# Modulation in column quarters, and the first dense products with the inner index outside over five tiles

## What was changed

Each block of 512 columns of w_ada is handled in two halves of 256 (h = 0, 1), so there are eight units of 1 MB, and the modulation is ready in four steps, each for two column blocks of h (k = 0 and 1, then 2 and 3, 4 and 5, 6 and 7). Units come in that order from memory, interleaved with the weight chunks; the first four have two semaphores each and the last four have one. The number of rows that TensorE multiplies is set for each unit (`PE_ROWS`). The dense products of the first tiles take k in the outer loop over tiles 0 to 4 as the modulation comes in (k = 0, 1 and k = 2, 3 over tiles 0 to 3, tile 4 joining with k = 0 to 3), and tile 5 is made last, in one go. Column blocks 4 to 7 of x are all transposed into bank 3, one after the other, where they used banks 7 and 6 in turn.

The diff, cut to its core:

```diff
-    MOD_ORDER = (0, 2, 1, 3)
-    PE_ROWS = {0: 3, 2: 4, 1: 2, 3: 3}
+    UNITS = ((0, 0), (2, 0), (0, 1), (2, 1), (1, 0), (3, 0), (1, 1), (3, 1))
+    PE_ROWS = (4, 4, 6, 4, 2, 3, 2, 3)
     GATE_SUMS = [("w_in", BC + 1), ("w_in", CG + 2)]
-    X_BANK = (0, 1, 2, 3, 7, 6, 7, 6)
+    X_BANK = (0, 1, 2, 3, 3, 3, 3, 3)
...
-            def ada_load(b):
+            def ada_load(u):
+                b, h = UNITS[u]
                 both = ada[:, 2 * b:2 * b + 2, :].rearrange("p q (k n) -> p (q k) n", k=4)
-                for i, (k0, k1) in enumerate(((0, 4), (4, 6), (6, 8))):
-                    sp.dma_start(both[:, k0:k1, :], wa[:, k0:k1, b * SEQ:(b + 1) * SEQ]).then_inc(s_ada[b][i], 16)
+                n_ = KT // len(s_ada[u])
+                for i, landed in enumerate(s_ada[u]):
+                    sp.dma_start(both[:, i * n_:(i + 1) * n_, h * 256:(h + 1) * 256],
+                                 wa[:, i * n_:(i + 1) * n_, b * SEQ + h * 256:b * SEQ + (h + 1) * 256]).then_inc(landed, 16)
 
             ada_load(0)
-            ada_load(2)
+            ada_load(1)
             src, (a, b) = chunk_src(0)
             first = raw[:, 0, 0:a * b].rearrange("p (a b) -> p a b", a=a)
             sp.dma_start(first[:, 0:4, :], src[:, 0:4, :]).then_inc(s_raw0, 16)
             sp.dma_start(first[:, 4:8, :], src[:, 4:8, :]).then_inc(raw_in[0], 16)
             chunk_load(1)
-            ada_load(1)
+            ada_load(2)
+            ada_load(3)
             chunk_load(2)
-            ada_load(3)
+            for u in range(4, 8):
+                ada_load(u)
             chunk_load(3)
             chunk_load(4)
...
             act.wait_ge(s_modc, 1)
             columns_hi(0)
             columns_hi(1)
-            split_hi(1)
+            for w in range(1, 4):
+                split_hi(w)
+            act.wait_ge(s_modc, 2)
             columns_hi(2)
             columns_hi(3)
-            for w in range(2, 6):
-                split_hi(w)
-            act.wait_ge(s_modc, 2)
+            split_hi(4)
+            split_hi(5)
+            act.wait_ge(s_modc, 3)
+            columns_hi(4)
             act.dma_start(cst[:, P:NKEEP], t["consts"][:, P:NKEEP]).then_inc(s_cst2, 16)
-            columns_hi(4)
+            columns_hi(5)
             act.dma_start(cstage[:], t["consts"][:, NKEEP:NCONST]).then_inc(s_cst2, 16)
+            act.wait_ge(s_modc, 4)
+            columns_hi(6)
             act.dma_start(gaterow, t["b_ada"][:, 2048:3072].to_broadcast((P, D))).then_inc(s_bcast, 16)
-            for ct in range(5, KT):
-                columns_hi(ct)
+            columns_hi(7)
...
-            def ada_sum(i):
-
-                b = MOD_ORDER[i]
-                part = adsum[:, 2 * b:2 * b + 2, :].rearrange("p a b -> p (a b)")
-                for k in range(PE_ROWS[b], KT):
-                    if k == PE_ROWS[b] and k < 4:
-                        dve.wait_ge(s_ada[b][0], 16)
-                    if k in (4, 6):
-                        dve.wait_ge(s_ada[b][k // 2 - 1], 16)
-                    if k == PE_ROWS[b]:
-                        ins = V.tensor_scalar(part, ada_rows(b, k), cact[:, k:k + 1], None, ALU.mult)
+            def own_row(u):
+                b, h = UNITS[u]
+                return bank(7)[32 * b:32 * b + 1, h * 256:(h + 1) * 256]
+
+            def ada_sum(u):
+
+                b, h = UNITS[u]
+                part = adsum[:, 2 * b + h, :]
+                rows_ = lambda k: ada_rows(b, k)[:, h * 256:(h + 1) * 256]
+                n_ = KT // len(s_ada[u])
+                for k in range(PE_ROWS[u], KT):
+                    if k == PE_ROWS[u] or k % n_ == 0:
+                        dve.wait_ge(s_ada[u][k // n_], 16)
+                    if k == PE_ROWS[u]:
+                        ins = V.tensor_scalar(part, rows_(k), cact[:, k:k + 1], None, ALU.mult)
                     else:
-                        ins = V.scalar_tensor_tensor(part, ada_rows(b, k), cact[:, k:k + 1], part, ALU.mult, ALU.add)
+                        ins = V.scalar_tensor_tensor(part, rows_(k), cact[:, k:k + 1], part, ALU.mult, ALU.add)
                     if k < KT - 1:
                         link(ins)
                 ins.then_inc(s_part, 1)
-                dve.wait_ge(s_part, i + 1)
-                dve.wait_ge(arow_ps, i + 1)
+                dve.wait_ge(s_part, u + 1)
+                dve.wait_ge(arow_ps, u + 1)
                 own = part[32 * b:32 * b + 1, :]
-                V.tensor_tensor(own, own, bank(7)[32 * b:32 * b + 1, :], ALU.add).then_inc(s_adsum, 1)
-
-            def modulation(h):
-
-                halves = lambda ap: ap.rearrange("p (a b) -> p a b", a=2)[:, :, 4 * h:4 * h + 4]
-                dve.wait_ge(s_mod, h + 1)
+                V.tensor_tensor(own, own, own_row(u), ALU.add).then_inc(s_adsum, 1)
+
+            def modulation(q):
+
+                halves = lambda ap: ap.rearrange("p (a b) -> p a b", a=2)[:, :, 2 * q:2 * q + 2]
+                dve.wait_ge(s_mod, q + 1)
                 link(V.tensor_tensor(halves(modc), halves(vcol[:, VOFF["b_ada"]:VOFF["b_ada"] + 16]), halves(bank(6)[:, 0:16]), ALU.subtract))
-                V.tensor_scalar(modc[:, 8 + 4 * h:12 + 4 * h], modc[:, 8 + 4 * h:12 + 4 * h], 1.0, None, ALU.add).then_inc(s_modc, 1)
-                dve.wait_ge(s_modc, h + 1)
+                V.tensor_scalar(modc[:, 8 + 2 * q:10 + 2 * q], modc[:, 8 + 2 * q:10 + 2 * q], 1.0, None, ALU.add).then_inc(s_modc, 1)
+                dve.wait_ge(s_modc, q + 1)
 
...
-            split_lo(1)
-            u_whole(2)
-            u_lo(2)
-            u_lo(3)
-            split_lo(2)
-            split_lo(3)
-            ada_sum(2)
-            split_lo(4)
-            split_lo(5)
-            ada_sum(3)
-            modulation(1)
-            for ct in range(4, KT, 2):
-                u_whole(ct)
-                u_lo(ct)
-                u_lo(ct + 1)
+            for w in range(1, 4):
+                split_lo(w)
+            for q in range(1, 4):
+                ada_sum(2 * q)
+                ada_sum(2 * q + 1)
+                modulation(q)
+                u_whole(2 * q)
+                u_lo(2 * q)
+                u_lo(2 * q + 1)
+                if q == 1:
+                    split_lo(4)
+                    split_lo(5)
 
...
-            def ada_product(i):
-
-                b = MOD_ORDER[i]
-                for k in range(PE_ROWS[b]):
-                    if k == 0:
-                        pe.wait_ge(s_ada[b][0], 16)
-                    ins = M(bank(7)[32 * b:32 * b + 1, :], cact[:, k:k + 1], ada_rows(b, k), start=k == 0, stop=k == PE_ROWS[b] - 1)
+            def ada_product(u):
+
+                b, h = UNITS[u]
+                n_ = KT // len(s_ada[u])
+                row = bank(7)[32 * b:32 * b + 1, h * 256:(h + 1) * 256]
+                if u % 4 >= 2:
+                    pe.wait_ge(s_adsum, u - 1)
+                for k in range(PE_ROWS[u]):
+                    if k % n_ == 0:
+                        pe.wait_ge(s_ada[u][k // n_], 16)
+                    ins = M(row, cact[:, k:k + 1], ada_rows(b, k)[:, h * 256:(h + 1) * 256], start=k == 0, stop=k == PE_ROWS[u] - 1,
+                            skip_group_check=True)
                 ins.then_inc(arow_ps, 1)
 
-            def ada_columns(i):
-
-                b = MOD_ORDER[i]
-                pe.wait_ge(s_adsum, i + 1)
-                for m in range(4):
-                    ins = M(bank(6)[:, 4 * b + m:4 * b + m + 1], adsum[:, 2 * b + m // 2, m % 2 * P:(m % 2 + 1) * P], negones[:, 0:1],
-                            start=True, stop=True)
+            def ada_columns(u):
+
+                b, h = UNITS[u]
+                pe.wait_ge(s_adsum, u + 1)
+                if u >= 2:
+                    pe.wait_ge(s_modc, u // 2)
+                for m in range(2):
+                    c = 4 * b + 2 * h + m
+                    ins = M(bank(6)[:, c:c + 1], adsum[:, 2 * b + h, m * P:(m + 1) * P], negones[:, 0:1],
+                            start=True, stop=True, skip_group_check=True)
                 return ins
 
             ada_product(0)
@@ -2422,33 +2440,51 @@
             part_tile(0, [0])
             part_tile(0, [1])
             part_tile(1, [0, 1])
+            ada_product(2)
+            part_tile(2, [0, 1])
+            part_tile(3, [0, 1])
+            ada_product(3)
+            ada_columns(2)
+            ada_columns(3).then_inc(s_mod, 1)
             part_tile(0, [2])
             part_tile(1, [2])
             part_tile(0, [3])
             part_tile(1, [3])
-            ada_product(2)
-            part_tile(2, range(4))
-            part_tile(3, range(4))
-            ada_product(3)
-            ada_columns(2)
+            ada_product(4)
+            part_tile(2, [2, 3])
+            part_tile(3, [2, 3])
+            ada_product(5)
+            x_columns(4)
             part_tile(4, range(4))
-            part_tile(5, [0])
-            ada_columns(3).then_inc(s_mod, 1)
-            x_columns(4)
```

(49 more changed lines are left out.)

## The computation

```python
c_act = silu(c)                                   # c is 1 x 1024
shift, scale, gate = split(c_act @ w_ada + b_ada, 3)  # w_ada is 1024 x 3072
h = layer_norm(x) * (1 + scale) + shift
proj = h @ w_in + b_in                            # w_in is 1024 x 12288
...
out = layer_norm(ALPHA * x + gate * (m @ w_out), ln_g, ln_b)
```

## The kernel as it stood

| what | before |
|---|---|
| median of three runs | 2137.65 us |
| the profiled execution, by its own time | 2137.98 us |
| its span in the trace | 2136.1 us |
| TensorE busy with matmuls | 2104.3 us (99%) |
| VectorE busy | 1434.2 us (67%) |
| ScalarE busy | 833.5 us (39%) |
| granted TensorE clock, share of full speed | 0.998 |
| GB/s moved in each 10 us from 0 to 60 us | 278, 373, 364, 370, 232, 207 |

### Profiler output for the unedited kernel

The page is one execution under the profiler, slowest core; times in us unless marked ns, Lnnn a source line. Parts: engine busy times, 40 slices in busy tenths (PEclk is TensorE's granted clock), DMA queues, the critical chain, the costliest instruction groups (busy, mean ns, idle before and its releaser), DMA issues.

```text
span 2136.1 us, 25152 instructions
## 1 busy us (share of the span) xinstructions
PE 2104.3 (99%) x10183; PEld 1733.5 (81%) x10183; DVE 1434.2 (67%) x1880; ACT 833.5 (39%) x1092; POOL 40.4 (2%) x67
## 2 busy tenths in 40 slices
PE   7999999999999999999999999999999999999998
PEld 4888888888888887888888888788788888888876
DVE  6899897953665748634856666964853476666696
ACT  3323232322352345344353333444544435333344
POOL 1000000000000100000000000000000000000000
PEclk9999999999999999999999999999999999999999
DMA  9432322332332232322234433853232223443385
GB/s 312 153 119 84 99 91 97 99 102 96 99 104 97 101 99 79 119 79 77 93 109 148 135 130 140 318 192 99 79 119 79 80 99 120 142 141 125 141 308 196
DMA packets 188855, 272.28 MB, mean 127 GB/s; under 512 B 5052, under 2 KB 154436, under 8 KB 187972
## 3 DMA queue, kind: packets, MB, share of 16 engines
q1 hardware_dynamic: 178432, 221.01, 30.8%
q0 software_dynamic: 4192, 27.84, 3.7%
q10 hardware_dynamic: 6116, 21.82, 2.7%
HBM read 244.96 MB, written 25.69 MB: 127 GB/s over the span
## 4 chain that ended last, share of the span: by engine, by line
PE 92%; DVE 5%; ACT 1%; issue 1%; DMA 0%; POOL 0%; SPq 0%; POOLq 0%; ACTq 0%; DVEq 0%
PE psum L2126 29%; PE psum L2128 29%; PE psum L2127 29%; DVE whl L577 1%; PE psum L2625 1%; PE psum L2657 1%; PE psum L2637 1%; PE psum L2355 1%; DMA ada<-in_w_ada 0%; PE psum L2580 0%; PE psum L2610 0%; PE psum L2596 0%; DVE mrow L1974 0%; PE psum L2150 0%; ACT hT L988 0%
## 5 line engine op out<-in xcount | busy, mean ns | idle before, releaser
L2126 PE MATMUL psum<-hT,whl 128*128 128x512 f32 (+1 forms) x2064 | 789.1, 382 | 2.7 <-DVE whl L577 1.4
L2128 PE MATMUL psum<-hT,whl 128*128 128x512 f32 (+1 forms) x2064 | 783.1, 379 | 0.0
L2127 PE MATMUL psum<-hT,whl 128*128 128x512 f32 (+1 forms) x2064 | 783.0, 379 | 0.0
L577 DVE TENSOR_TENSOR whl<-raw,whl 128x1024 fp32r<-128x1024 f32 x361 | 437.3, 1214 | 264.7 <-ACT whl L570 264.5
L570 ACT ACTIVATE whl<-raw 128x1024 fp32r<-128x1024 f32 x361 | 376.8, 1048 | 334.1 <-PE psum L2128 287.8
L2126 PEld LDWEIGHTS psum<-hT,whl 128*128 128x128 f32 x2064 | 388.1, 188 | 83.1 <-issue 6.7
L2128 PEld LDWEIGHTS psum<-hT,whl 128*128 128x128 f32 x2064 | 388.2, 188 | 73.5
L2127 PEld LDWEIGHTS psum<-hT,whl 128*128 128x128 f32 x2064 | 388.3, 188 | 71.7 <-issue 0.2
L2126 PE MATMUL psum<-whl,hT 128*128 128x512 f32 (+1 forms) x320 | 112.2, 351 | 1.9 <-DVE whl L577 1.9
L2127 PE MATMUL psum<-whl,hT 128*128 128x512 f32 (+1 forms) x320 | 111.0, 347 | 0.0
L2128 PE MATMUL psum<-whl,hT 128*128 128x512 f32 (+1 forms) x320 | 111.0, 347 | 0.0
(11 more groups left out here) (346 smaller groups left out, 2561.5 us busy)
## 6 DMA issues: line engine op xcount, KB each, us to landing
raw<-in_w_in SPq DMA_DIRECT2D x87, 1024.0 KB, 5.1
raw<-in_w_up SPq DMA_DIRECT2D x44, 1024.0 KB, 6.2
raw<-in_w_down SPq DMA_DIRECT2D x22, 1024.0 KB, 5.6
s_by_pair<-sstage POOLq DMA_DIRECT2D x22, 768.0 KB, 4.1
ff_r<-s_by_pair ACTq DMA_DIRECT2D x22, 768.0 KB, 6.5
raw<-in_w_branch SPq DMA_DIRECT2D x12, 1024.0 KB, 5.1
raw<-in_w_out SPq DMA_DIRECT2D x12, 1024.0 KB, 5.0
raw<-in_w_down SPq DMA_DIRECT2D x20, 512.0 KB, 5.5
```

The lines of the kernel that those rows point to most:

```text
L577: nc.vector.tensor_tensor(whl_view(w, 1), raw_view(w), whl_view(w, 0).bitcast(F), ALU.subtract).then_inc(w_lo, 1)
L2126: M(out_, stat_hi, mov_hi, start=start, stop=False, **kw)
L2127: M(out_, stat_hi, mov_lo, start=False, stop=False, **kw)
L2128: return M(out_, stat_lo, mov_hi, start=False, stop=stop, **kw)
```

## Forecast, written ahead of the run

The prediction took TensorE to set the end; -5.5 (earlier start) + 4.5 (added products) + 9.4 (waits) - 0.5 (small matmuls) gave +7.9 us, shaded to +7: 2144.7 us, range 2140.5 to 2149.0.

## On the chip

The edit cost 0.62% of the run time.

The changed kernel took 2151.02 us (median of four runs, 2149.36 to 2152.12) against 2137.73 us before: a ratio of 1.0062 (95% interval 1.005 to 1.0074), 13.3 us slower. In a later session the same kernel took 2150.38 us (median of five, 2149.01 to 2151.97). The profiled execution took 2149.36 us, with a span of 2147.2 us. That is 11.4 us more than the profiled one of before, so its trace shows the smaller end of the loss. One execution of one experiment's kernel (the kernel before with a cover taken away) took 2769 us at a mean clock of 0.716, and is left out of its numbers.

A forecast was written before the change was run, and what follows sets the result against it.

The forecast's parts named there:

- The first term: Ahead of the first modulation step: two units instead of two blocks, 2.1 MB less to load, so 5.5 us won.
- The added products: w_ada products on TensorE behind the first dense product: 20 half rows instead of five rows, plus 4.5 us.
- the one on the waits: TensorE waits while modulations become usable blocks, for bank 3 and for weight splits: 10.6 us, less 1.2 us idle before.
- the one on the small matmuls: TensorE's small matmuls other than the w_ada products: said to cancel within half a microsecond, entered as -0.5 us.
- the second step: Products for k = 2 directly behind the second modulation step: chain of 3.2 us open, plus 0.7 us ahead of them.
- the third at 2.4: Behind the third modulation step: 0.9 us of products cover part of the chain, leaving 2.4 us open.
- the fourth at 2.4: Fourth modulation step: about 0.6 us waiting for the sums, then 1.8 us, as two products of 0.7 cover the rest.
- the single bank: Blocks of x that go through bank 3 one by one: 0.9 us more waiting.
- the first weight splits: Wait of TensorE for the first weight splits: about 1 us.
- The 1.2 us of idle time taken off: Idle time in the opening of the kernel before: 1.2 us subtracted from the 10.6 us of new waits.
- Shading the sum: Whole sum lowered from +7.9 to +7 us, as some waits will overlap.
- VectorE's half rows: VectorE's sums for the fourth modulation step: eleven half rows at 0.4 us each, half of the 0.78 of before.

## Afterwards

### Why the prediction was wrong

The forecast was a loss of 7 us, to 2144.7 us, with a range up to 2149.0. The direction was right; the kernel took 2151.0 us, 13.3 us more than before, outside the range.

The main cause of the loss is that TensorE has nothing to do while a modulation step becomes a usable block of h. The change puts the first products that need a step almost directly behind it, and does so three times where the kernel before had one large step, so much of a chain of about 3 us over TensorE, VectorE and ScalarE lies open: idle times of 2.94, 1.98 and 1.45 us where the kernel before had none. A fourth, 0.94 us, is the wait for the last column block, whose transposes now go through the same bank as the others'. With some 6 us of independent products moved behind the second and third step, and no work added or removed, the changed kernel took 2144.5 instead of 2150.4 to 2151.0 us: half of the loss is in the order of these few products. Moving 2.1 us of products in the kernel before from behind its second modulation to ahead of it cost 4.1 us there.

Term by term, in the profiled execution, up to the product with which the first tile after the six early ones starts (where the opening ends: 11.8 us later, 83.17 us instead of 71.39):

| term | forecast | measured |
|---|---|---|
| earlier first dense product (28.05 to 22.68 us) | -5.5 | -5.4 |
| more w_ada products behind it (4.5 to 9.2 us) | +4.5 | +4.8 |
| columns and transposes of x, without four slow transposes | -0.5 | +1.2 |
| idle time behind the first dense product (0.6 to 7.9 us) | +9.4 | +7.3 |
| dense products and four transposes at the lower clock | 0 | +3.15 |
| rest, mostly switches between kinds of matmuls | 0 | +0.75 |
| sum | +7.9 | +11.8 |

- The first term held: 2.1 MB less to load ahead of the first step were put at 5.5 us, from the 373 GB/s of before, and were worth 5.4. This is all that the change wins.
- The added products held in size, and they are on the path: with seven of the half rows of w_ada moved from TensorE to VectorE the kernel took 3.8 us less (2146.55 against 2150.38). In the traces of the two, 3.1 us of that are the products, 1.9 us are fewer slow products, and 1.3 us came back as a wait for VectorE's sums.
- The step that failed is the one on the waits. It counted each idle time only once, as if the products behind it ran at full speed, so the sum had no term for the clock. Behind the two longest idle times, the granted clock was 0.66 over 5 us, since for part of that time TensorE ran at 1.2 instead of 2.4 GHz. In the profile 12 products took 4.53 us, where they took 2.96 once the idle times were filled with 27 products whose results nobody reads, and later four transposes and nine products took 4.20 against 2.62: 3.15 us together. With the idle times filled the clock stayed at 1.00 and the opening ended 2.1 us sooner; 1.35 us came back as a wait for VectorE's sums. In the median that kernel took 2149.64 us, only 0.7 to 1.4 us less than the changed one and still above the forecast range, so the clock is a part of the loss and not its bulk. In the kernel before with 2.1 us of cover taken away, the profile shows 2.2 us of idle time and 1.1 us of slower matmuls; the fastest execution lost 2.1 us, the slowest 5.4.
- A second step failed with a size of its own, the one on the small matmuls. They were said to cancel and entered the sum as -0.5 us; they rose by 1.2. Three groups of columns stand behind the first dense product, not two, and two of them took 0.2 and 0.4 us longer than the third, with short waits for the last sums inside them.
- The waits themselves were right in place and over-counted in size: the second step was put at 3.9 us and left TensorE idle for 2.94, the third at 2.4 (1.98), the fourth at 2.4 (1.45), the single bank at 0.9 (0.94), the first weight splits at 1 (0.55). The 1.2 us of idle time taken off for the kernel before hold 0.64 us that lie ahead of its first dense product and belong to the first term. That the over-count of 2.1 us makes up for the small matmuls is luck.
- Shading the sum from 7.9 to 7 us, because some waits would overlap, went the wrong way. The 6.3 us between the 7 forecast and the 13.3 measured are these 0.9, the 3.9 of the table (of which 0.4 are made good later in the kernel), and 1.9 by which the median lost more than the profiled execution. Of this last part, a second profile of the same kernel shows 1.0 us, with the same idle times and 1.1 us more in the dense products; the rest stays open.
- VectorE's half rows were put at 0.4 us, half of a whole row; they started 0.52 us apart. The eleven of the fourth step took 6.3 us with the two adds of TensorE's row (59.15 to 65.48 us). That is why TensorE waited 1.34 to 1.38 us for those sums in three kernels in which it came to them earlier.

The Trainium skill ("VectorE: DVE Perf Modes", the section on the TRN2 errata) says that each VectorE operation pays a fixed cost besides its elements. The traces agree: one such operation takes 0.484 us for 256 columns and 0.751 us for 512.

### What to carry to other kernels

When a stage is cut into steps so that it can start sooner, each step brings its own latency chain. Count the independent work that stands behind each step, and hold some back for it, before counting what the earlier start wins: here 5.4 us were won and 7.3 us of idle time came in. Price an idle time of TensorE like the longest ones here (1.98 to 2.94 us) with what its clock may cost afterwards, 0 to about 2.5 us each in these profiles, and with a range, since this part differs from one execution to the next. Halving an operation halves its elements, not its time.

### What the runs showed that was not expected

- Idle times of 2.94, 2.23 and 1.98 us were each followed by a stretch of products 0.43 us apart at least once; those of 1.34 to 1.45 and 0.94 us in these profiles were not. The same 1.98 or 1.99 us was followed by 6 such products in one profile of the changed kernel and by 8 in the other, by 5 where only the second step had been covered, and by none in the kernel with fewer rows of w_ada on TensorE. The Trainium skill ("TensorE: Matmul & The Clock Gate", Part 1) says that the chip's watch over TensorE's activity runs on its own time and does not start anew with the kernel. The spread of 3.3 us of the kernel whose cover was taken away, against 1.5 us in the kernel before beside it, would fit that; no run here tests it.
- The first eight half-width products took 3.50 us and the next eight 1.89 us. In the executions where this slow start reached into the next matmuls, the first dense product came at 22.91 to 23.23 us, not at 22.52 to 22.68. The granted clock of 10 to 20 us reads 1.00 in the changed kernel's profile all the same, so why they were slow stays open.
- With w_ada loaded in rows of 1 KB, not 2 KB, the rate was 343, 348 and 349 GB/s in the three stretches from 10 to 40 us, against 373, 364 and 370 before, at a higher busy share of the DMA engines (1.11 against 1.06 in the first). No run changed the row size alone. None of the idle times of TensorE behind its first dense product ended with a load.
